# Expert choice split by token tile, counting moved between the shared expert's hidden halves, the third h behind the choice

### What does this kernel compute?

```python
h = rms_norm(x, norm2_g) * (1.0 + sc2) + sh2          # 384 x 1024
scores = sigmoid(h @ w_router)                         # 384 x 64
biased = scores + router_bias
grp_score = sum(top_k(biased in 8 groups of 8, 2))     # per group
masked = where(group is one of the best 4, biased, -inf)
idx = top_k(masked, 6)
w = scores[idx]; w = w / sum(w) * 2.5                  # the gates
routed = sum over e of gates[e] * (silu(h @ w1[e]) * (h @ w3[e])) @ w2[e]
shared = (silu(h @ ws1) * (h @ ws3)) @ ws2
x = x + g2 * (routed + shared)
```

### What does the change do?

The router's scores of tiles 0 and 1 get their sigmoid and are turned on their own, ahead of the third tile's; the third tile's scores go to another bank. DVE runs the choice twice, for tiles 0 and 1 and then for tile 2, and writes the third H only after that. On PE the counting comes after shared part (0, 1); part (1, 0) is cut in two around the ids and part (1, 1) follows whole. DVE makes the ranking ahead of the gates, and the ids ahead of the shared product and of posM.

```diff
 # PE
-                def router(cols):
+                def router(cols, ps):
 ...
+                def scores_turned(tiles, ps):
+                    for j in tiles:
+                        ins = nc.tensor.transpose(ps[:, j * E:(j + 1) * E], lgT[:, j * P:(j + 1) * P], ident[0:E, 0:E])
+                    ins.then_inc(r_T, 1)
 ...
-                router(two)
+                router(two, bank[0])
                 pe.wait_ge(ws_in, 32)
                 shared_hidden(0, 0, 0, 4, two)
                 normed_turned(2)
+                pe.wait_ge(r_sg, 1)
+                scores_turned((0, 1), bank[1])
                 shared_hidden(0, 0, 4, KC, two, done=False)
                 pe.wait_ge(n2_hT, 6)
-                router(last)
+                router(last, bank[5])
                 shared_hidden(0, 0, 0, KC, last)
-                pe.wait_ge(r_sg, 1)
-                for j in range(NT):
-                    ins = nc.tensor.transpose(bank[1][:, j * E:(j + 1) * E], lgT[:, j * P:(j + 1) * P], ident[0:E, 0:E])
-                ins.then_inc(r_T, 1)
+                pe.wait_ge(r_sg, 2)
+                scores_turned((2,), bank[5])
                 shared_hidden(0, 1, 0, KC)
-                shared_hidden(1, 0, 0, KC)
 ...
                 ins.then_inc(pos_mm, 1)
-                shared_hidden(1, 1, 0, 4)
+                shared_hidden(1, 0, 0, 4)
                 pe.wait_ge(sel_ok, PERM_READY)
 ...
-                shared_hidden(1, 1, 4, KC)
+                shared_hidden(1, 0, 4, KC)
+                shared_hidden(1, 1, 0, KC)
 # ACT
                 squares2(2)
+                act.wait_ge(r_mm, 1)
+                nc.scalar.activation(lgT[:, 0:2 * P], bank[0][0:E, 0:2 * P], ACT.Sigmoid).then_inc(r_sg, 1)
                 h2_rows(2)
                 act.wait_ge(r_mm, 2)
-                nc.scalar.activation(lgT, bank[0][0:E, 0:TOK], ACT.Sigmoid).then_inc(r_sg, 1)
+                nc.scalar.activation(lgT[:, 2 * P:TOK], bank[5][0:E, 2 * P:TOK], ACT.Sigmoid).then_inc(r_sg, 1)
 # DVE; choose holds the instructions of the old choice, each on the columns of tiles j0 to j1
                 second_h(1)
-                dve.wait_ge(n2_xn, 3)
-                second_h(2)
 ...
+                def choose(j0, j1, ps):
+                    n, c, gs = j1 - j0, slice(E * j0, E * j1), slice(EG * j0, EG * j1)
 ...
+                    step(nc.vector.tensor_copy(sc[:, c], ps[:, c]))
+                    step(tt(tiles(bi), tiles(sc), bias_b.unsqueeze(1).to_broadcast([P, n, E]), ALU.add))
+                    for g in range(EG * j0, EG * j1):
+                        ins = nc.vector.max(mx[:, 8 * g:8 * g + 8], bi[:, EGS * g:EGS * g + EGS])
+                    step(ins)
 ...
+                    return tt(MS[:, c], gtm[:, c], cum[:, c], ALU.add)
+
                 dve.wait_ge(r_T, 1)
-                step(nc.vector.tensor_copy(sc, bank[1][:, 0:NT * E]))
 ...
-                tt(MS, gtm, cum, ALU.add).then_inc(sel_ok, 1)
-                dve.wait_ge(sel_ok, 1)
-                step(tt(tmpE, sc, MS, ALU.mult))
 ...
-                ins.then_inc(sel_ok, 1)
-                shared_hidden(0)
+                choose(0, 2, bank[1])
+                dve.wait_ge(r_T, 2)
+                choose(2, 3, bank[5]).then_inc(sel_ok, 1)
+                dve.wait_ge(n2_xn, 3)
+                second_h(2)
 
                 dve.wait_ge(pos_mm, COUNTED)
 ...
                 ts(perm, order[0:E, 0:E + NBK], rank_c, None, ALU.is_equal).then_inc(sel_ok, 1)
+                dve.wait_ge(sel_ok, MS_READY)
+                step(tt(tmpE, sc, MS, ALU.mult))
 ...
+                ins.then_inc(sel_ok, 1)
+                dve.wait_ge(pos_mm, IDS_DONE)
+                nc.vector.tensor_copy(ids64, bank[1][0:1, 0:E]).then_inc(sel_ok, 1)
+                shared_hidden(0)
                 step(stt(out=posM, in0=bank[0][:, 0:NT * E], scalar=1.0, in1=MS, op0=ALU.add, op1=ALU.mult))
                 ts(posM, posM, 1.0, None, ALU.subtract).then_inc(sel_ok, 1)
-                dve.wait_ge(pos_mm, IDS_DONE)
-                nc.vector.tensor_copy(ids64, bank[1][0:1, 0:E]).then_inc(sel_ok, 1)
                 shared_hidden(1)
```

More of the change, by code:

```diff
@@ L1123, in build @@
         (sh_mm, sh_si, sh_ok, sy_mm, sy_ok, xp_ok) = [sem(n) for n in ("sh_mm", "sh_si", "sh_ok", "sy_mm", "sy_ok", "xp_ok")]
-        MS_READY, GT_READY, PERM_READY, POSM_READY, IDS_READY, CAP_READY = range(1, 7)
+        MS_READY, PERM_READY, GT_READY, IDS_READY, POSM_READY, CAP_READY = range(1, 7)
         COUNTED, IDS_DONE, PG_TURNED, PB_DONE, CAP_DONE = range(1, 6)
@@ L1463, in _ @@
                 two, last = slice(0, 2 * P), slice(2 * P, TOK)
-                def router(cols):
+                def router(cols, ps):
                     for c in range(KC):
-                        ins = nc.tensor.matmul(bank[0][0:E, cols], w_r[:, c, :], hT[:, c, cols], start=c == 0, stop=c == KC - 1)
+                        ins = nc.tensor.matmul(ps[0:E, cols], w_r[:, c, :], hT[:, c, cols], start=c == 0, stop=c == KC - 1)
                     ins.then_inc(r_mm, 1)
+                def scores_turned(tiles, ps):
+                    for j in tiles:
+                        ins = nc.tensor.transpose(ps[:, j * E:(j + 1) * E], lgT[:, j * P:(j + 1) * P], ident[0:E, 0:E])
+                    ins.then_inc(r_T, 1)
                 def shared_hidden(f, k, c0, c1, cols=slice(0, TOK), done=True):
@@ L1862, in shared_hidden @@
                     tt(hs[:, f], hs[:, f], bank[3 + 2 * f][:, 0:TOK], ALU.mult).then_inc(sh_ok, 1)
-                dve.wait_ge(r_T, 1)
-                step(nc.vector.tensor_copy(sc, bank[1][:, 0:NT * E]))
[L1866 to L1904, removed]
@@ L1905, in _ @@
-                step(ins)
-                tt(MS, gtm, cum, ALU.add).then_inc(sel_ok, 1)
-                dve.wait_ge(sel_ok, 1)
-                step(tt(tmpE, sc, MS, ALU.mult))
[L1909 to L1912, removed]
-                ins.then_inc(sel_ok, 1)
@@ L1914, in _ @@
-                shared_hidden(0)
+                low = const[:, C_LOW:C_LOW + 64].rearrange("p (a b) -> p a b", a=EG)
+                g8 = lambda v: v.rearrange("p (g k) -> p g k", k=EGS)
+                def choose(j0, j1, ps):
+                    n, c, gs = j1 - j0, slice(E * j0, E * j1), slice(EG * j0, EG * j1)
+                    tiles = lambda v: v[:, c].rearrange("p (j e) -> p j e", j=n)
+                    r4 = lambda v: v[:, c].rearrange("p (j a b) -> p j a b", j=n, a=EG)
+                    step(nc.vector.tensor_copy(sc[:, c], ps[:, c]))
[3 more added lines that the diff above has]
+                    step(ins)
+                    mxv = mx[:, c].rearrange("p (g k) -> p g k", k=8)
+                    step(tt(gsc[:, gs], mxv[:, :, 0], mxv[:, :, 1], ALU.add))
+                    gi = gsc[:, gs].rearrange("p (j g) -> p j g", j=n).unsqueeze(3).to_broadcast([P, n, EG, EG])
+                    gj = gsc[:, gs].rearrange("p (j g) -> p j g", j=n).unsqueeze(2).to_broadcast([P, n, EG, EG])
+                    tt(r4(gtm), gj, gi, ALU.is_gt)
+                    step(tt(r4(eqm), gj, gi, ALU.is_equal))
+                    step(tt(r4(eqm), r4(eqm), low.unsqueeze(1).to_broadcast([P, n, EG, EG]), ALU.mult))
+                    step(tt(gtm[:, c], gtm[:, c], eqm[:, c], ALU.add))
+                    step(nc.vector.tensor_reduce(rnk[:, gs], g8(gtm[:, c]), AX_X, ALU.add))
+                    step(ts(gm[:, gs], rnk[:, gs], float(EGK), None, ALU.is_lt))
+                    step(ts(gneg[:, gs], gm[:, gs], BIG, -BIG, ALU.mult, ALU.add))
+                    step(tt(g8(msk[:, c]), g8(bi[:, c]), gm[:, gs].unsqueeze(2).to_broadcast([P, n * EG, EGS]), ALU.mult))
+                    step(tt(g8(msk[:, c]), g8(msk[:, c]), gneg[:, gs].unsqueeze(2).to_broadcast([P, n * EG, EGS]), ALU.add))
+                    for j in range(j0, j1):
+                        ins = nc.vector.max(th8[:, 8 * j:8 * j + 8], msk[:, E * j:E * j + E])
+                    step(ins)
+                    for j in range(j0, j1):
+                        th = th8[:, 8 * j + TOPK - 1:8 * j + TOPK]
+                        ts(gtm[:, E * j:E * j + E], msk[:, E * j:E * j + E], th, None, ALU.is_gt)
+                        ins = ts(eqm[:, E * j:E * j + E], msk[:, E * j:E * j + E], th, None, ALU.is_equal)
+                    step(ins)
+                    step(nc.vector.tensor_reduce(ngt[:, j0:j1], tiles(gtm), AX_X, ALU.add))
+                    ts(lim[:, j0:j1], ngt[:, j0:j1], -1.0, float(TOPK), ALU.mult, ALU.add)
+                    for j in range(j0, j1):
+                        ins = nc.vector.tensor_tensor_scan(cum[:, E * j:E * j + E], eqm[:, E * j:E * j + E], eqm[:, E * j:E * j + E],
+                                                           0.0, ALU.add, ALU.bypass)
+                    step(ins)
+                    for j in range(j0, j1):
+                        ins = stt(out=cum[:, E * j:E * j + E], in0=cum[:, E * j:E * j + E], scalar=lim[:, j:j + 1],
```

(15 more changed lines are left out.)

### What did one profiled run look like?

The page is one execution under the profiler, slowest core; times in us unless marked ns, Lnnn a source line. Parts: engine busy times, 40 slices in busy tenths (PEclk is TensorE's granted clock), DMA queues, the critical chain, the costliest instruction groups (busy, mean ns, idle before and its releaser), DMA issues.

```text
span 973.2 us, 14245 instructions
## 1 busy us (share of the span) xinstructions
PE 890.2 (91%) x5616; PEld 483.0 (50%) x5616; DVE 409.8 (42%) x1003; ACT 195.4 (20%) x426; POOL 108.5 (11%) x103
## 2 busy tenths in 40 slices
PE   1879996999998999999989999899899899899974
PEld 1435665755576555456635354245245245236432
DVE  4594497599021133256343332232233233222246
ACT  4124323211223100142211210211211211211212
POOL 0299990000000000000000000000000000000002
PEclk9679998999997999999999999999999999989997
DMA  9985126020144811111999999999999999999991
GB/s 265 407 340 218 61 114 217 32 99 1 40 169 167 318 66 48 81 66 41 426 420 411 428 424 426 427 425 427 426 427 427 417 426 426 427 426 386 376 406 67
DMA packets 50087, 272.50 MB, mean 280 GB/s; under 512 B 5729, under 2 KB 14343, under 8 KB 21535
## 3 DMA queue, kind: packets, MB, share of 16 engines
q1 hardware_dynamic: 48706, 267.31, 67.3%
q10 hardware_dynamic: 1312, 4.25, 1.4%
HBM read 268.30 MB, written 3.24 MB: 279 GB/s over the span
## 4 chain that ended last, share of the span: by engine, by line
PE 53%; DMA 9%; ACT 2%; DVE 2%; issue 2%; SPq 2%; DVEq 0%
PE bank L1583 16%; PE bank L1622 8%; PE bank L1559 6%; PE bank L1604 6%; DMA sb<-w 6%; PE bank L1450 4%; DMA sb_W<-w 4%; PE bank L1436 3%; PE bank L1419 2%; PE bank L1473 2%; PE bank L1507 1%; PE bank L1440 1%; DVE sb L1968 1%; SPq L1139 1%; PE bank L1467 1%
## 5 line engine op out<-in xcount | busy, mean ns | idle before, releaser
L1583 PE MATMUL bank<-sb 128*32 128x512 f32 (+2 forms) x1312 | 190.0, 609 | 13.5 <-DMA sb_W<-w 7.2
L1583 PEld LDWEIGHTS bank<-sb 128*32 128x32 f32 (+2 forms) x1312 | 56.1, 116 | 113.1 <-issue 112.1
L1770 POOL TENSOR_TENSOR sb_W<-sb_W,sb 128x1024 f32<-128x1024 f32 x3 | 7.0, 2379 | 803.0 <-DMA sb_W<-x_dram 803.0
L1604 PE MATMUL bank<-sb 128*32 128x512 f32 (+2 forms) x552 | 89.1, 609 | 6.3 <-ACT sb L1726 4.1
L1559 PE MATMUL bank<-sb_Y,sb_ST 128*128 128x512 f32 x312 | 82.9, 414 | 5.0 <-DVE sb L2155 1.8
L760 PE MATMUL bank<-early 128*128 128x384 f32 x256 | 82.8, 486 | 0.0
L1968 DVE TENSOR_TENSOR sb<-sb,bank 128x512 f32<-128x512 f32 x78 | 53.7, 688 | 62.3 <-PE bank L1559 61.1
L1622 PE MATMUL bank<-sb_S,sb_H 128*128 128x512 f32 (+1 forms) x336 | 74.3, 380 | 0.9 <-DVE sb L1968 0.9
L1559 PEld LDWEIGHTS bank<-sb_Y,sb_ST 128*128 128x128 f32 x312 | 54.1, 190 | 39.3 <-DVE sb L1968 13.5
L1622 PEld LDWEIGHTS bank<-sb_S,sb_H 128*128 128x128 f32 x336 | 59.3, 188 | 18.2 <-issue 6.0
L2072 DVE TENSOR_TENSOR sb_Y<-bank,sb_Y 128x512 fp32r<-128x512 f32 x52 | 36.0, 692 | 71.0 <-ACT sb_Y L1731 71.0
(11 more groups left out here) (291 smaller groups left out, 1123.8 us busy)
## 6 DMA issues: line engine op xcount, KB each, us to landing
sb<-w SPq DMA_DIRECT2D x161, 1024.0 KB, 17.6
sb_W<-w SPq DMA_DIRECT2D x31, 1024.0 KB, 21.1
sb<-w_ada SPq DMA_DIRECT2D x15, 1024.0 KB, 7.7
early<-w_in SPq DMA_DIRECT2D x12, 1024.0 KB, 11.0
early<-w_ada SPq DMA_DIRECT2D x9, 1024.0 KB, 23.9
sb<-w_out SPq DMA_DIRECT2D x1, 4096.0 KB, 18.1
sb<-ada_dram SPq DMA_DIRECT2D x6, 512.0 KB, 15.8
early<-w_proj_s SPq DMA_DIRECT2D x1, 2560.0 KB, 15.8
```

The source lines that it names most:

```text
L1583: ins = nc.tensor.matmul(bank[2 + p % 2][c0:c0 + w, :], XT[:, c, P * p + c0:P * p + c0 + w], gate_up_weights(units)[:, :, c, :], start=c = ...
L1604: ins = nc.tensor.matmul(bank[y_bank[p][h]][c0:c0 + w, :], hidT[:, f, c0:c0 + w], down_weights(units)[:, f, 512 * h:512 * h + 512], start= ...
```

### How fast was the old version?

| what | value |
|---|---|
| time, median of 3 | 972.76 us (971.58 to 973.17) |
| profiled execution, span | 973.2 us |
| PE busy | 890.2 us (91%) |
| DVE busy | 409.8 us (42%) |
| ACT busy | 195.4 us (20%) |
| moved by DMA | 272.50 MB, mean 280 GB/s |
| waits of PE for weight loads, from 440 us on | 18.7 us in 7 waits |

### Faster or slower?

Run time went up by 0.51%.

The changed kernel took 977.47 us (median of 4 executions, 975.18 to 980.24) against 972.96 us (971.58 to 973.81) before: ratio 1.0051, 95% interval 1.0027 to 1.0074, so slower by about 4.5 us. Its profiled execution is the quickest of those four, 975.18 us with a span of 973.0 us. The span before was 973.2 us: these two executions are equally long, and the loss isn't in this pair; the profiled execution of the kernel before, some 975.1 us as device time (its span and the 1.86 us that lie outside it in this kernel), was itself longer than the four timed ones. Timed three times more, beside the experiments, the same kernel came to ratios of 1.0008 (0.9994 to 1.0022), 1.0044 (1.0021 to 1.0067) and 1.0015 (0.9995 to 1.0035). Weighted by executions (36 in all), the mean loss over the four timings is 2.4 us, with a standard error of 0.4 us from the scatter within the timings.

A forecast was written before the change was run, and what follows sets the result against it. PE's unbroken chain was taken to set the moment near 525 to 530 us when loads run dry, with a fixed transfer time after it; -3.4 us on the ids is swallowed, +1.4 us through PE gives 974.1 us, range 971.4 to 976.2.

The forecast's parts named there:

- earlier ids buy nothing: Weight loads near 525 to 530 us: ids 3.4 us earlier only lengthen the dry spell, since PE frees the buffers.
- The rival: Weight stream: the dry spell is no real bound, the 3.4 us head start lasts, 969.4 us; faster by over 0.2%: chance 0.16.
- The times of the choice: Choice of experts on DVE: two tiles 7.5 us, one 5.3 us, complete near 447.7 us, 3.1 us earlier; ids about 453.6 us.
- +1.4 us through PE: PE idles about 1.6 us before the count, starts the first batch about 1.4 us later, and everything behind the dry moment follows.

### Why was the prediction wrong?

The main cause that the runs point to is PE's idle spell of 1.36 us before the counting: in the new order PE has 5.4 us of shared-expert matmuls left to cover the choice of experts, and the choice ends later than they do. With the first quarter of shared part (1, 0) moved into that gap, and all else of the change kept, the kernel took 973.05 us (ratio 1.0006, 0.9986 to 1.0026) and, on another chip, 973.64 us (1.0005, 0.9988 to 1.0021), no loss beyond the noise; both times together that is 1.15 us less than the changed kernel beside it, with a standard error of 0.5 us. With the counting put back behind the whole of part (1, 0) it took 972.69 us (0.9994, 0.9976 to 1.0011). How the idle spell costs time is seen in one trace only, through a fall of PE's clock right behind it, worth 3.6 us at the end. The rest of the loss, and most of the 4.5 us of the first timing, is not traced to a cause.

Point by point:

- That earlier ids buy nothing, because the loads run dry near 525 us until PE frees buffers: right. The ids came 3.7 us earlier, and the DMA share between 525 and 530 us fell from 0.91 to 0.13. With the gap filled by real work, so that PE was on time, a head start of 4 us still left the time at +0.1 us, with a standard error of 0.7 us. The rival, that the stream would keep its 3.4 us and the time fall to 969.4 us, was wrong.
- The times of the choice: right. Forecast 7.5 us for two tiles and 5.3 us for one, measured 7.4 and 5.4 us; ids forecast at 453.6 us, written at 453.33 us; idle of PE forecast at 1.6 us, measured 1.36 us; the first batch forecast 1.4 us later and found 1.4 us later.
- The step that failed is the term "+1.4 us through PE", which said that PE starts the first batch 1.4 us later and that everything behind it, the end too, moves by just that. Its size at the start was right, its price at the end was not, in either direction. As a delay it cost nothing: from the router's first matmul to the end, three of four traced executions of the changed kernel took 545.1 to 545.4 us, against 545.5 us before. As an idle spell it can cost more: in the fourth, the clock granted to PE fell behind the spell from 1.0 to 0.5, the eight matmuls ahead of the ids took 4.97 us instead of 2.85 us, and the execution took 549.0 us. The prediction had no term for the clock. The one trace of the kernel before and six traces of the reordered or delayed kernels, in which PE is never idle at this place, have no such fall there; one fall in four against none in seven is too little to show that the idle spell brings it.
- The prediction also had no term for time outside the span. The split choice makes it 0.35 us longer, in every timing.
- The size of the miss is partly the luck of the first timing, or its chip. The forecast of 974.1 us was 1.4 us up on the 972.76 us known then, 1.1 us up on 972.96 us; the first four executions were 4.5 us up, the mean of all 36 was 2.4 us.
- The pure delay costs no more than was forecast, perhaps less. With the kernel before made 1.4 us late by needless matmuls, the time rose by 1.3 us with a standard error of 0.8 us (545.6 us from the router on, in its trace); with the gap of the change itself filled by needless matmuls, by 0.35 us with an error of 0.5 us. A delay of 4.2 us cost 5.8 us with an error of 0.9 us, of which its trace shows 3.4 us.

The traces show how far the delay goes and where it vanishes. Counted from the router's first matmul, PE's first six waits for weights end 1.4, 1.4, 1.9, 2.2, 1.9 and 0.9 us later than before, so up to there the delay moves everything, as predicted. It is paid back at the last load. PE in the kernel before, with its window (the clock ahead of the DMA share):

```profile
927.68 7.07 PE L1583 MATMUL bank<-sb 128*32 128x512 f32 x64 [2.85 <-DMA sb<-w]
946.92 5.32 PE L1604 MATMUL bank<-sb 128*32 128x512 f32 x32 [2.15 <-DMA sb<-w]
946.90:951.90 5.00, 4.98 (x32) 1.41 (x32) 1.77 (x2) 0.60 (x1) 1.40 (x1) 0.66 0.33 138
```

and in the kernel after, in its first profile:

```profile
928.55 8.77 PE L1588 MATMUL bank<-sb 128*32 128x512 f32 x64 [2.89 <-DMA sb<-w]
947.89 3.64 PE L1609 MATMUL bank<-sb 128*32 128x512 f32 x32 [0.55 <-ACT sb L1733]
947.90:952.90 5.00, 3.63 (x32) 0.92 (x32) 3.98 (x5) 1.20 (x2) 1.71 (x1) 1.00 0.30 124
```

Before, PE waits 2.15 us for the last weights and then needs 5.32 us for 32 matmuls, with its clock down. After, the clock falls one wait earlier (64 matmuls in 8.77 us instead of 7.07 us), so PE comes later still to this place, finds the weights there, waits 0.55 us for ACT only, keeps its clock and needs 3.64 us. So the delay fits into a wait that was there anyway, and with the wait a clock fall is saved. The changed kernel's two other traces without the fall behind the idle spell end in the same way, and that is why these profiles are no longer than the one before.

A saving further up doesn't last. At 628 us, before and after:

```profile
628.00:633.00 5.00, 3.66 (x20) 1.27 (x24) 1.68 (x4) 0.00 (x0) 0.00 (x0) 0.66 1.02 431
628.00:633.00 5.00, 2.37 (x25) 0.97 (x28) 2.71 (x6) 0.55 (x2) 0.00 (x0) 1.00 1.01 428
```

Both wait 2.63 us for weights just there. Before, the clock then falls, and the 64 matmuls of the tile take 8.77 us; after, it doesn't fall here and they take 7.07 us. But at the next weights PE waits 5.09 us where it waited 2.99 us before, and goes on 1.9 us later: there the loads set the time, and PE's gain is lost. Such falls come behind PE's waits for weights several times in every trace behind 620 us, at places that differ between kernels.

What stays open is where the mean loss of 2.4 us comes from. By the prices that the traces show, 0.35 us outside the span, nothing for the delay and 3.6 us for a clock fall behind the idle spell, the fall would have to come in over half of the executions (an estimate); one of four traces had it. None of the other three executions of the first timing was traced, so it is an inference, not shown, that it made their 976.18 to 980.24 us. Two rivals were not tested. The chip: the loss was 1.0, 1.6 and 4.5 us on three chips. And the part ahead of the router: one traced execution of the changed kernel took 977.16 us with 545.1 us of it from the router on, less than before, so its length comes from instructions that the change leaves alone. The timed executions of the kernel before range from 968.9 to 979.8 us too.

The Trainium skill, "TensorE: Matmul & The Clock Gate", Part 1: The HAM clock gate, names two levels, 1.2 and 2.4 GHz, and a third for a die on which three or more cores run dense matmuls. In this kernel of one core the traces agree: every clock that they record is 1.0 or 0.5. The same part says of a kernel's warm-up that the number of matmuls that run slow differs from run to run. No run here looks at the warm-up for this, but the traces show the like further on: the same kernel with the same idle spell, 1.36 to 1.37 us, kept its clock three times and lost it once.

### What carries over to other kernels?

When work is moved up on a chain, count how much cover the engine that feeds the whole schedule has left, and leave some over: here 1.4 us of matmuls moved into the gap kept the earlier ids at no loss beyond the noise. Price an idle spell of PE not by its length alone: here the length cost nothing at the end of three traces, and a clock fall behind it cost 3.6 us in the fourth. Follow a delay to the last instruction before it goes into the sum, since a later wait can take it up. And an earlier start of a transfer stream was worth nothing here, where a stall between it and the end is set by buffers that another engine frees.

### What did the runs show of the hardware that had not been expected?

- A pause of 1.37 us on PE was followed by a granted clock of 0.5 within 3 us in one of four traces, and by none in the other three.
- The device time is longer than the span by 1.86 us in the mean for the kernel before, 1.85 and 1.82 us for its two delayed copies, and by 2.19 to 2.24 us for all kernels with the split choice. So about 0.35 us of the loss of every kernel with the split choice lies outside the span. The cause is open.
- The same instructions ahead of the router, unchanged in all kernels, ended anywhere from 425.0 to 429.9 us. In the trace with 429.9 us the granted clock was 0.50 from 160 to 170 us and 0.65 from 170 to 180 us, where it was 0.70 and 1.00 in a trace with 425.2 us. A difference of 1 us between two profiles has to be counted from a common instruction, not from the start.
